# Gated linear attention, memory softmax and rotary embedding of a two-layer trunk: order of ScalarE's work, and operands in PSUM

## What was changed

- Linear attention: ScalarE issues the exponential of step n ahead of the other work that stood behind step n - 1. The gates of all four heads are made up to the first step of head 1, in buffers of their own. State updates, states, outputs and sample outputs of the head before move one step ahead.
- Memory attention: ScalarE leaves the exponentials in PSUM, and VectorE reads them from there and normalizes them with two instructions in place of four.
- Head norms: the root stays in bank 6, where the sum was; a head sum waits until the multiplication of the one before is done.
- Rotary embedding: VectorE multiplies gain and cosine straight from the product's bank, ScalarE keeps a copy times the gain, which TensorE turns, and the root is multiplied last.

```diff
@@ TensorE
             def head_sum(i, width):
                 if i >= 1:
-                    pe.wait_ge(s_hln, i)
+                    pe.wait_ge(s_hn, i)
...
             for hh in range(H):
                 for l in range(NSTEP):
                     level_scores(hh, l)
-                    if l == 0 and hh + 1 < H:
-                        gate_products(hh + 1)
...
+                    if hh == 0:
+                        if l in (0, 3, 7):
+                            gate_products({0: 1, 3: 2, 7: 3}[l])
...
+                    else:
+                        if l == 0:
                             state_updates(hh - 1)
-                        if l in (3, 4):
-                            outs(hh - 1, l - 3)
+                        if l in (2, 3):
+                            outs(hh - 1, l - 2)
...
@@ layer B's projection
+                if n - 3 in ROPE_B:
+                    pe.wait_ge(s_rc, ropes_before(n - 2))
                 step_product(U_KV, EV_KV, NORM_KV, n, t, c)
...
-                if n - 2 in ROPE_B:
-                    i = ROPE_B.index(n - 2)
-                    pe.wait_ge(s_hn, HN_B + n - 1)
+                if n - 1 in ROPE_B:
+                    i = ROPE_B.index(n - 1)
+                    pe.wait_ge(s_ev, EV_KV + n)
                     if i:
-                        pe.wait_ge(s_rok, i)
-                    pe.matmul(banks[7][:, 0:CH], swap, HEAD_B[n - 2][0], start=True, stop=True).then_inc(s_rsw, 1)
+                        pe.wait_ge(s_rs_, 2 * i)
+                    pe.matmul(banks[7][:, 0:CH], swap, turn_in[:, i % 2], start=True, stop=True).then_inc(s_rsw, 1)
@@ ScalarE
-                rstd_of(banks[6][:, 0:width], rstd[:, i % 2, 0:width], 1.0 / HD, s_hln, s_hrs, i)
+                rstd_of(banks[6][:, 0:width], banks[6][:, 0:width], 1.0 / HD, s_hln, s_hrs, i)
...
-                            op = nc.scalar.activation(mem_pr[L][:, j], banks[3 + par][:, r * MEM:(r + 1) * MEM], ACT.Exp,
+                            head = banks[3 + par][:, r * MEM:(r + 1) * MEM]
+                            op = nc.scalar.activation(head, head, ACT.Exp,
...
-            for hh in range(H):
-                for l in range(NSTEP):
...
+            def between_decays(hh, l):
+
+                if hh == 0:
+                    if l in (0, 1, 2):
+                        gates(1, l)
+                    if l in (3, 4, 5):
+                        gates(2, l - 3)
+                    if l in (7, 8):
+                        gates(3, l - 7)
...
+                if hh == 1 and l == 0:
+                    gates(3, 2)
...
+            for n in range(NSTEP * H):
+                decays(n // NSTEP, n % NSTEP)
+                if n >= 1:
+                    between_decays((n - 1) // NSTEP, (n - 1) % NSTEP)
@@ ScalarE, layer B's projection
+                if n in ROPE_B:
+                    i, g = ROPE_B.index(n), HEAD_B[n][1]
...
+                    nc.scalar.activation(turn_in[:, i % 2], banks[n % 3][:, 0:CH], ACT.Copy, scale=gain[:, g:g + 1]).then_inc(s_ev, 1)
+                    head_square(HN_B + n, banks[n % 3][:, 0:CH])
@@ VectorE
-                    for j in range(H):
-                        op = nc.vector.tensor_scalar(mem_pr[L][:, j], mem_pr[L][:, j], rsums[:, j:j + 1], None, ALU.mult)
+                    for par in range(2):
+                        pair = slice(2 * par, 2 * par + 2)
+                        op = nc.vector.tensor_tensor(mem_pr[L][:, pair], banks[3 + par][:].rearrange("p (r m) -> p r m", r=2),
+                                                     rsums[:, pair].unsqueeze(2).broadcast_to([P, 2, MEM]), ALU.mult)
...
-                    if l == 2 and hh >= 1:
+                    if (hh, l) in ((0, 4), (0, 7), (1, 1)):
+                        log_decays({4: 1, 7: 2, 1: 3}[l])
+                    if l == 1 and hh >= 1:
                         states(hh - 1)
-                    if l == 4 and hh + 1 < H:
+                    if l == 5 and hh + 1 < H:
                         cumulate(hh + 1)
@@ VectorE, layer B's projection
-                if n - 2 in ROPE_B:
...
-                    nc.vector.tensor_tensor(x, x, rope[:, 0, chunk(c)], ALU.mult).then_inc(s_rc, 1)
+                    nc.vector.scalar_tensor_tensor(out=x, in0=banks[n % 3][:, 0:CH], scalar=gain[:, g:g + 1], in1=rope[:, 0, chunk(c)],
+                                                   op0=ALU.mult, op1=ALU.mult).then_inc(s_rc, 1)
+                if n - 1 in ROPE_B:
...
+                    nc.vector.tensor_tensor(x, x, turned, ALU.add).then_inc(s_rs_, 1)
...
+                        nc.vector.tensor_tensor(x, x, root, ALU.mult).then_inc(s_hn, 1)
```

More of the change, by code:

```diff
@@ L183, in trunk_program @@
         hsq = at("hsq", [P, 2, CH], O_C + 12608)
-        rstd = at("rstd", [P, 2, CH], O_C + 15360)
+        turn_in = at("turn_in", [P, 2, CH], O_C + 15360)
         zero = at("zero", [P, 1], O_C + 18112)
@@ L270, in trunk_program @@
         O_WS = O_W + 12288
-        st_ring = [at("st_ring0", [P, NB, DV], O_X + 28736), at("st_ring1", [P, NB, DV], O_WS + 8192)]
+        st_ring = [at("st_ring0", [P, NB, DV], O_X + 28736), at("st_ring1", [P, NB, DV], O_WS + 8224)]
         k_one = at("k_one", [P, H, 2, P], O_WS)
@@ L274, in trunk_program @@
         v_one = at("v_one", [P, H * DV], O_H + 5 * ROW)
-        gate_bufs = [(at("z_0", [P, T], O_H + 5 * ROW + 5120)[:], at("zt_0", [P, T], O_C + 12608)[:])] + [(ring[:, 0], ring[:, 1])] * 3
+        zt = at("zt", [P, T], O_X + 57408)
+        gate_bufs = [(at("z_0", [P, T], O_H + 5 * ROW + 5120)[:], at("zt_0", [P, T], O_C + 12608)[:])] + [(z, zt[:]) for z in (ring[:, 0], ring[:, 1], at("z_3", [P, T], O_WS + 4096)[:])]
         cks = [at("ck_a", [P, 2, NB, MEM], O_X + 20480), at("ck_b", [P, 2, NB, MEM], O_H)]
@@ L322, in trunk_program @@
             "gate_landed", "sample_gates_landed", "out_rstds", "out_normed", "outs_turned", "outs_gated", "mix_hi", "mix_split"))
-        s_rope, s_rsw, s_rc, s_rs_, s_rok = (sem("rope_" + n) for n in ("landed", "swapped", "cos", "sin", "done"))
+        s_rope, s_rsw, s_rc, s_rs_ = (sem("rope_" + n) for n in ("landed", "swapped", "cos", "sin_and_sum"))
         s_tri_in, s_tri, s_sel, s_ones3, s_kp, s_hsp = (sem(n) for n in (
@@ L381, in trunk_program, with rope_done, ropes_before @@
         ROPE_STAGED = [ROPE_B.index(STEPS_B.index(tc)) for tc in STAGED]
-        ROPE_K = 6
         HN_B = 10
+        def rope_done(i):
+            return HN_B + ROPE_B[i] + 1
+        def ropes_before(n):
+            return sum(1 for i in ROPE_B if i < n)
         MEM_AT = ([12 + 3 * i for i in range(NBLK)], [6 + 3 * i for i in range(NBLK)])
@@ L557, in _ @@
                         pool.wait_ge(s_bc, NBLK * (hh + 1))
-                    if hh == 0 and l == 2:
+                    if hh == 0 and l == 1:
                         pool.wait_ge(s_prep, SP_KEYS_CLEAR)
@@ L574, in _ @@
                     nc.gpsimd.tensor_tensor(dhi, hi_, ref, ALU.subtract).then_inc(s_df, 1)
+            pool.wait_ge(s_as, H)
+            split_unit(U_AOUT)
             pool.wait_ge(s_clo, A_CLO - 1)
@@ L602, in _ @@
             pool.wait_ge(s_wused, U_KV + NB_IN)
-            pool.wait_ge(s_rok, ROPE_K)
+            pool.wait_ge(s_hn, rope_done(2 * NCH - 1))
             for t in range(2):
@@ L835, in state_updates @@
                 pe.wait_ge(s_kt, 2 * hh + 2)
-                pe.wait_ge(s_zb, 3 * min(hh + 3, H))
+                pe.wait_ge(s_zb, 3 * H)
                 if hh == 0:
@@ L878, in sample_keys @@
                 pe.wait_ge(s_prep, SP_KEYS)
+                pe.wait_ge(s_zb, 9)
                 pe.wait_ge(s_sxk, SK_VALUES)
@@ L911, in _ @@
                     level_scores(hh, l)
-                    if l == 0 and hh >= 2:
-                        sample_outs(hh - 2)
-                    if l == 0 and hh + 1 < H:
-                        gate_products(hh + 1)
[L916 to L922, removed]
-                        if l == 1:
+                    if hh == 0:
+                        if l in (0, 3, 7):
+                            gate_products({0: 1, 3: 2, 7: 3}[l])
+                        if l == 1:
+                            sample_values()
+                        if l == 5:
+                            sample_keys()
+                        if l in (2, 4, 6, 7):
+                            mem_samples(0, (l - 1) // 2 if l < 7 else 3)
+                    else:
+                        if l == 0:
                             state_updates(hh - 1)
-                        if l in (3, 4):
-                            outs(hh - 1, l - 3)
+                        if l in (2, 3):
+                            outs(hh - 1, l - 2)
                         if l in (5, 6):
@@ L930, in _ @@
                             sample_updates(hh - 1)
-            sample_outs(H - 2)
+                        if l == 8:
+                            sample_outs(hh - 1)
             state_updates(H - 1)
@@ L1075, in _ @@
             pe.wait_ge(s_tri, 1)
-            pe.wait_ge(s_rok, len(ROPE_B))
```

(119 more changed lines are left out.)

16 lines of the change are left out of this document (5 added, 11 removed).

## The computation

```python
# layer A: gated linear attention (4 heads, DK 128, DV 192) beside memory cross-attention (4 heads x 64, 256 keys)
q, k, v, g, glr, mq = split(rms_norm(h) @ a_w_in)
log_a = log_sigmoid(glr @ a_w_gate2 + a_b_gate) / 16
S_t = diag(exp(log_a_t)) S_{t-1} + k_t^T v_t ;  o_t = q_t S_t
tok = rms_norm(o) * silu(g)
mem_o = softmax(rms_norm(mq) @ mk.T / 8) @ mv
h = h + concat(tok, mem_o) @ w_out ;  h = h + swiglu(rms_norm(h))
# layer B: k, v, and the queries of three dilated windows
k, v = split(rms_norm(h) @ w_kv) ;  k = rope(rms_norm(k) * g_k)
q, mq = split(rms_norm(h) @ b_w_in) ;  q = rope(rms_norm(q) * g_q)
# windowed attention beside memory cross-attention, output projection, swiglu
```

## Baseline

| what | value |
|---|---|
| median of three runs | 2679.75 us |
| the profiled execution: time, span | 2679.86 us, 2678.0 us |
| mean granted TensorE clock, share of full speed | 0.963 |
| TensorE busy (matmul), share of the span | 2522.6 us, 94% |
| VectorE, ScalarE, GpSimd busy | 1081.8, 521.0, 906.0 us |
| chain that ended last | TensorE 88%, VectorE 7%, ScalarE 3%, issue 2%, DMA 1% |
| 67 to 330 us (layer A's projection): TensorE busy of 263 us | 259.25 us, clock 1.00 |
| 400 to 470 us (linear attention): TensorE busy of 70 us | 51.65 us, clock 0.71 |
| 470 to 540 us (linear attention): TensorE busy of 70 us | 47.77 us, clock 0.80 |
| 540 to 610 us (linear attention): TensorE busy of 70 us | 50.02 us, clock 0.88 |
| 1480 to 1530 us (layer B's projection): TensorE busy of 50 us | 41.74 us, clock 0.94 |
| 1530 to 1580 us (layer B's projection): TensorE busy of 50 us | 46.72 us, clock 0.94 |

### One profiled run, no edit

One profiled execution on the slowest core, in us unless ns is written; L12 is line 12 of the kernel. 1 busy time (PEld: TensorE's weight loads), 2 busy tenths in 40 slices (PEclk: granted clock), 3 DMA queues, 4 the chain that ended last, 5 costly groups with the idle time before them and its releaser, 6 DMA issues.

```text
span 2678.0 us, 40376 instructions
## 1 busy us (share of the span) xinstructions
PE 2522.6 (94%) x16293; PEld 2414.5 (90%) x16293; DVE 1081.8 (40%) x1682; ACT 521.0 (19%) x1115; POOL 906.0 (34%) x449
## 2 busy tenths in 40 slices
PE   7999977669999999999999799998999999999999
PEld 6999966668999999999999688776899999999998
DVE  5312134554633333333334556613733333333333
ACT  5322123432200000000002444023300000000000
POOL 4332332213343333333334432300243333333332
PEclk9999987889999999999999899979999999999999
DMA  5111221113111111111111400410111111111112
GB/s 203 48 32 40 66 101 38 38 49 136 40 48 47 47 47 43 44 46 47 41 45 48 166 25 24 160 75 1 32 51 44 47 47 47 47 43 44 47 47 72
DMA packets 41140, 154.93 MB, mean 58 GB/s; under 512 B 4801, under 2 KB 11457, under 8 KB 38865
## 3 DMA queue, kind: packets, MB, share of 16 engines
q1 hardware_dynamic: 33024, 112.29, 13.2%
q10 hardware_dynamic: 8016, 41.21, 4.0%
HBM read 135.17 MB, written 18.33 MB: 57 GB/s over the span
## 4 chain that ended last, share of the span: by engine, by line
PE 88%; DVE 7%; ACT 3%; issue 2%; DMA 1%; POOL 0%; DVEq 0%; ACTq 0%; SPq 0%; POOLq 0%
PE bank L628 25%; PE bank L630 24%; PE bank L629 24%; PE bank L827 2%; PE bank L1244 1%; PE bank L1219 1%; PE bank L1239 1%; PE bank L1216 1%; PE bank L1107 1%; PE bank L654 1%; PE bank L714 1%; PE bank L694 1%; DVE xt L1784 1%; PE bank L647 1%; PE bank L1068 0%
## 5 line engine op out<-in xcount | busy, mean ns | idle before, releaser
L628 PE MATMUL bank<-x_hi,w_hi 128*128 128x344 f32 (+1 forms) x3304 | 1073.1, 325 | 22.6 <-DVE x_lo L2308 8.0
L629 PE MATMUL bank<-x_lo,w_hi 128*128 128x344 f32 (+1 forms) x3304 | 1057.9, 320 | 0.0
L630 PE MATMUL bank<-x_hi,w_lo 128*128 128x344 f32 (+1 forms) x3304 | 1057.8, 320 | 0.0
L517 POOL TENSOR_TENSOR w_hi<-w_raw,zero 128x1024 fp32r<-128x1024 f32 x176 | 340.0, 1932 | 1495.9 <-PE bank L630 1440.2
L628 PEld LDWEIGHTS bank<-x_hi,w_hi 128*128 128x128 f32 x3304 | 626.0, 189 | 36.0 <-issue 32.5
L629 PEld LDWEIGHTS bank<-x_lo,w_hi 128*128 128x128 f32 x3304 | 625.7, 189 | 2.3 <-issue 0.5
L630 PEld LDWEIGHTS bank<-x_hi,w_lo 128*128 128x128 f32 x3304 | 625.6, 189 | 0.0
L519 POOL TENSOR_TENSOR w_lo<-w_raw,w_hi 128x1024 fp32r<-128x1024 f32 x176 | 435.8, 2476 | 13.8
L2116 DVE TENSOR_TENSOR hid<-sil,bank 128x344 f32<-128x344 f32 x132 | 67.6, 513 | 773.4 <-PE bank L630 728.9
L628 PE MATMUL bank<-hid_hi,w_hi 128*128 128x344 f32 x1056 | 339.7, 322 | 1.2 <-issue 1.2
L629 PE MATMUL bank<-hid_lo,w_hi 128*128 128x344 f32 x1056 | 337.7, 320 | 0.0
(11 more groups left out here) (307 smaller groups left out, 1797.5 us busy)
## 6 DMA issues: line engine op xcount, KB each, us to landing
w_raw<-in_w SPq DMA_DIRECT2D x187, 512.0 KB, 3.5
h<-in_x SPq DMA_DIRECT2D x3, 1376.0 KB, 8.1
h_spill<-h ACTq DMA_DIRECT2D x1, 4128.0 KB, 11.8
h<-h_spill ACTq DMA_DIRECT2D x1, 4128.0 KB, 13.5
out_y<-h ACTq DMA_DIRECT2D x3, 1376.0 KB, 5.7
g_spill<-ring ACTq DMA_DIRECT2D x6, 516.0 KB, 2.6
h<-in_x ACTq DMA_DIRECT2D x1, 3096.0 KB, 10.4
st_ring<-in_state SPq DMA_DIRECT2D x4, 768.0 KB, 4.6
```

The costliest lines, as they stand in the source:

```text
L517: nc.gpsimd.tensor_tensor(w_hi[:, s], w_raw[:, s], zero[:].broadcast_to([P, 1024]), ALU.add).then_inc(s_whi, 1)
L628: pe.matmul(out, wh, xh, start=(i == 0), stop=False)
L629: pe.matmul(out, wh, xl, start=False, stop=False)
L630: mm = pe.matmul(out, wl, xh, start=False, stop=(i == n - 1))
```

## On the chip

New time over old: 0.989, so faster.

The changed kernel takes 2642.01 us (median of four runs, 2635.05 to 2653.33), beside 2680.14 us for the kernel before (2665.77 to 2680.88): 38 us between the medians; the ratio is 0.989, 95% interval 0.9856 to 0.9924. The predicted time was 2652 us.

A forecast was written before the change was run, and what follows sets the result against it. The prediction took TensorE to bound the kernel almost everywhere (88% of the chain), so only its standing could pay: 20 + 7 + 1 = 28 us off 2680 gave 2652 us, range 2622 to 2674.

The forecast's parts named there:

- 20 us from the linear attention: Linear attention: exponentials ahead, gates in head 0 and states one step earlier save 20 us of TensorE's waits for kept scores.
- 7 us from layer B's projection: Layer B's projection: reading memory probabilities from PSUM, with two wider multiplications, saves 7 of the 8.8 us TensorE stood once.
- 1 us from layer A: Layer A's memory attention: the change gives perhaps 1 us.
- 10 us for ScalarE's waits for states: Linear attention: about half of ScalarE's 19.7 us of waits for the previous head's states is saved, 10 us.
- 9 us for three gates: Linear attention: moving the gates into head 0 saves three gates of about 3 us each.
- 1 us for all else: Linear attention: 1 us more, beside the state waits and the gates, within the 20 us.
- hardly touched: Start of the kernel: the first 67 us hardly change.
- its way to the slow side: Head sums wait for VectorE's last multiplication, 2.61 us in 24 rotary steps, 63 us: about 2715 us; slower by over 1% 0.06.
- Elsewhere the products fill TensorE and the rotary work is hidden: Layer B's projection outside the 8.8 us wait: TensorE is kept busy, so the changed rotary work gains nothing.
- Might also be granted a higher clock: Linear attention: denser work might get a higher clock; no size given, it only stretched the range downward.

## Afterwards

### Why the prediction was right in the time and wrong in its terms

The prediction said 2652 us, in a range of 2622 to 2674; 2642 us were measured. Its sum was 20 us from the linear attention, 7 us from layer B's projection and 1 us from layer A. By stages of the two profiled executions it was 25.6, 12.9 and -8.7 us: 29.8 us where 28 were forecast. That the total came so near is luck in part: two terms were 5.6 and 5.9 us too small, and layer A, put down as a small gain, lost 8.7 us. Of the 38.5 us that the linear attention and layer B's projection gained, 18.8 us are the same matmuls at a higher granted clock, which the sum left out. The spans of the two profiled executions, 2678.0 and 2633.5 us, differ by more than the stages; the window attention, unchanged, took 94.0 us in one and 80.2 in the other, by the granted clock, 0.81 and 0.98.

- **Main cause, the order in the linear attention: right.** With this order alone put back, and all else changed, the linear attention took 238.7 us for 211.4 in the changed kernel (237.0 before), and the span was 2659.5 us for 2633.5.
- **Its 20 us of waits: too many.** The prediction priced the new order at 20 us by TensorE's waits, and a higher clock at nothing. TensorE stood 68.0 us of the linear attention before and 56.7 after, 11.2 us less. The other 14.4 us of the 25.6 are the clock.
- **The parts of the 20 us: wrong.** The prediction counted 10 us for ScalarE's waits for states, 9 us for three gates and 1 us for all else. With the states put back one step later the linear attention became 4.8 us shorter, 206.6 us. Only two gates left their heads, as head 1's gate stood in head 0 before too; with these two back it grew by 3.6 us, and TensorE stood 1.6 us more. If the moves simply add up, that leaves 26.8 us (25.6 - 3.6 + 4.8) to the remaining ones, above all the exponentials ahead of ScalarE's other work and TensorE's sample outputs one step earlier; this is a remainder and not a measurement of either. The one run that put the exponentials behind the other work (278.0 us for 211.4) also made ScalarE wait longer for outputs, 79.0 us for 41.5, so it does not price them alone. The chain of the kernel before shows the mechanism at the first step of head 1, where score, gate product, gate evacuation and exponential follow one another (start us, us, what):

```profile
431.85 3.78 PE bank L827 x16
435.64 3.75 PE bank L743 x6
439.41 0.55 ACT ring L1401
439.95 0.95 ACT dec L1524
```

  In the changed kernel that step fell from 12.5 to 4.1 us; with the gate still in its head, but the exponential ahead of it, it took 3.3 us. The failed step is "about half of the state waits, 10 us": a wait of ScalarE was priced as if it would vanish. ScalarE's 19.7 us of waiting for states did go, but its waiting for the outputs that it normalizes rose from 21.4 to 41.5 us. In head 1 the step with VectorE's state updates took 8.3 us as the second step in place of 7.5 as the third, and the one with ScalarE's norms 11.6 us as the fourth in place of 10.4 as the fifth.
- **Layer A, "perhaps 1 us" and the first 67 us "hardly touched": wrong.** The first score of the linear attention came 8.7 us later. The root in the sums' bank makes each head sum wait for VectorE's multiplication, 10.5 us in three waits where there were 2.0 us before. With a buffer of their own for layer A's roots the first score came at 375.7 us, as before (376.2). With rotation and head norms put back, and the memory attention still changed, it came at 376.8 us, so the 1 us from memory attention is not seen. The prediction named the wait of the head sums as its way to the slow side, but priced it in layer B's 24 rotary steps, where it cost 0.9 us; it struck where VectorE had 10 us of other work queued ahead of a 0.47 us instruction. What the loss cost the whole kernel is less sure: with the separate buffer the span fell by 2.9 us only, as head 0 of the linear attention then ran at a clock of 0.70 for 0.81.
- **Layer B's probabilities, 7 of 8.8 us: right in size.** The prediction counted 7 us of the one wait of 8.8 us in which TensorE stood behind the memory probabilities. With rotation and norms as before but the probabilities from PSUM, the projection took 198.9 us, 7.2 less than before: 5.8 us in which TensorE no longer stood, and 1.4 us of shorter matmuls at 0.99 for 0.98.
- **"Elsewhere the products fill TensorE and the rotary work is hidden": wrong by 5.7 us.** The rotation from PSUM took the projection from 198.9 to 193.2 us: 2.7 us of standing and 3.0 us of shorter matmuls, at 1.00 for 0.99. Before, VectorE's product with the cosine, of two SBUF operands, took 0.51 to 0.52 us in 17 of its 24 times and 2.69 to 2.72 us in seven, each of them while GpSimd was splitting weights. One of the seven and GpSimd's instruction beside it, in the kernel before (start us, us, line, operation):

```profile
1521.97 2.69 POOL L519 TENSOR_TENSOR w_lo<-w_raw,w_hi 128x1024 fp32r<-128x1024 f32 x1
1522.33 2.69 DVE L2204 TENSOR_TENSOR k_b<-k_b,rope 128x344 f32<-128x344 f32 x1
```

  With one of the two operands in PSUM the longest of the 24 took 0.578 us, also beside GpSimd, as here in the changed kernel:

```profile
1505.80 1.90 POOL L599 TENSOR_TENSOR w_raw<-w_raw,gain 128x1024 f32<-128x1024 f32 x1
1506.53 0.58 DVE L2237 SCALAR_TENSOR_TENSOR k_b<-bank,gain,rope 128x344 f32<-128x344 f32 x1 [1.29 <-ACT hsq L1323]
```

  With the old rotation and the new probabilities TensorE still waited 3.1 us once for probabilities that stood behind such a product of 2.62 us. The Trainium skill, SBUF — State Buffer, "Who interferes with whom", says that a VectorE instruction with two SBUF inputs contends with a GpSimd instruction that reads SBUF, and one with at most one SBUF input outside the two-port modes does not; by that rule the trace agrees, 2.72 us against 0.578.
- **"Might also be granted a higher clock": it was,** 0.85 for 0.79 over the linear attention, where the same 1,052 matmuls were busy 154.7 us for 169.0. That is within the 25.6 us and not beside them. It goes with the order: with the old order put back the clock was 0.79 again. But it is not fixed by it: two other kernels with the changed linear attention had 0.82 and 0.86.

### What to carry to other kernels

Before pricing a wait of one engine, follow the same producer through the orders of the others: a wait that only changes the place where it is met is worth nothing, and here an earlier state update cost 4.8 us. A buffer saved by working in place makes the next writer wait until the last reader's engine has come to that instruction in its own order; look for the place in the program where most other work stands ahead of it, not where the operation is most frequent. When two traces are compared, cut them into stages first, set aside what differs in untouched code, and part each stage into time in which the bounding engine stood and time in which it was busy: here 11.2 of 25.6 us were waits, the rest was the clock.

### What the runs showed of the hardware

The granted clock made equal work differ by as much as the parts of the change: the 813 matmuls of the window attention were busy 87.32 us at a clock of 0.81 and 73.53 us at 0.98. The window attention is the same in all eight kernels profiled here; it took 80.2 to 81.0 us at 0.96 to 0.98 in six of them, and 91.8 and 94.0 us at 0.82 and 0.81 in the other two. After a pause of 12.7 to 12.9 us without a matmul ahead of the linear attention, head 0's 236 matmuls were busy 36.03 us in the changed kernel and 42.61 us in the one that differs from it only in the buffer of layer A's roots. The scores of the first three steps of head 0, in the changed kernel and then in the other (start and end us, length, busy us of TensorE, its weight loads, VectorE, ScalarE and GpSimd with instructions, granted clock, DMA share, GB/s):

```profile
384.90:388.40 3.50, 3.46 (x17) 3.37 (x17) 1.94 (x2) 0.00 (x0) 3.50 (x3) 0.55 0.21 87
390.40:392.40 2.00, 2.00 (x17) 1.88 (x18) 0.46 (x1) 1.98 (x3) 0.00 (x0) 1.00 0.00 0
394.50:397.90 3.40, 3.40 (x19) 3.17 (x19) 2.17 (x4) 2.15 (x3) 1.68 (x2) 0.56 0.00 0
```

```profile
375.70:379.40 3.70, 3.69 (x17) 3.48 (x17) 1.92 (x2) 0.00 (x0) 3.70 (x3) 0.50 0.19 78
383.20:386.90 3.70, 3.70 (x17) 3.48 (x17) 2.14 (x4) 3.51 (x4) 0.77 (x1) 0.50 0.01 2
389.80:393.40 3.60, 3.60 (x16) 3.38 (x16) 1.75 (x4) 2.77 (x4) 0.38 (x1) 0.50 0.00 0
```

At 1.00, the 2.4 GHz level, a step's scores took 2.00 us; at 0.50, the 1.2 GHz level, 3.6 to 3.7 us. The one kernel had the higher level for its second step, the other for none of the three. Why is not shown: with rotation and head norms put back the linear attention started nearly as early, at 376.8 us, and head 0 had the 0.81 of the changed kernel. So an earlier start of a stage need not come through: 9.2 us gained ahead of the linear attention shortened that kernel by 2.9 us.
